# One tile's gate products on GpSimd, and gate weights and first chunks moved: hybrid short-conv and RG-LRU block

## Chip, cores and metric

The kernel runs on 8 cores of one Trainium2 chip, each core with its own part of the batch and no exchange between them. The metric is the device time in microseconds of the slowest core. The engines are TensorE (PE, with its weight loads PEld), VectorE (DVE), ScalarE (ACT), GpSimd (POOL) and SyncE (SP, which here only issues DMAs); "issue" of a transfer is by SyncE or GpSimd.

## What is computed

```python
h = rmsnorm(x, g_norm) * (1 + scale) + shift       # adaLN; scale, shift, gate from c
z = h @ w_in                                       # sc_b, sc_c, sc_v, sc_g, rg_v, rg_g, m_a, m_b
u = conv3(sc_c * sc_v)
y_a = (sc_b * u * silu(sc_g)) @ sc_w_out           # mixer A
v = conv4(rg_v)
r, i = sigmoid(v @ w_a + b_a), sigmoid(v @ w_x + b_x)   # block-diagonal, 16 heads of 80
a = exp(-8 * r * softplus(-lam))
hr = scan(a, sqrt(1 - a * a) * (i * v))            # h_t = a_t h_(t-1) + b_t
y_b = (hr * silu(rg_g)) @ rg_w_out                 # mixer B
merged = sigmoid(m_a + b0) * y_a + sigmoid(m_b + b1) * y_b
out = rmsnorm(x + gate * (merged @ w_out), g_final)
```

Batch 16, sequence 2048, model width 1024, recurrent width 1280; the output is float32.

## The kernel before

A core has two sequences, cut into 8 tiles of 512 frames (0 to 3 and 4 to 7). Channels lie on the partitions, in chunks of 128, frames along the row, so each product with weights is 8 or 10 matmuls of 128x128 by 128x512 into one of 8 PSUM banks, which are taken in turn.

The work is a list of items, a letter with tile and chunk. `P` squares and normalises 128 frames of input (into a buffer of bf16 rows), `T` turns them to hT (for tiles 0 and 1 by TensorE, from tile 2 on by four transposing DMAs from SyncE's queue and eight scalings of ScalarE, L971). `A` and `B` (chunks 0 to 7) are the projections of mixer A, `R` (chunks 0 to 9) those of mixer B's input and gate, `G` the block-diagonal gates of a chunk with the scan behind it. `G` needs the chunk's own bf16 copy and half chunks of its neighbours, which VectorE copies (`cm_copy`, L1260). `Z` are the merge gates, `Y` the projections of both mixers for one output chunk (mixer A's half at L890, mixer B's at L896, which needs all ten products of scanned state and gate of the tile), `V` the two halves of the adaLN gate rows (L905), `O` the output projection (L910) of 128 frames, `L` the load of x for the residual. In the text Z0.6 is item Z, tile 0, chunk 6. Tiles 0 and 1 are worked together (the strings `OPEN` and `PAIR`), tile 2 starts while they end, and from tile 3 on a fixed pattern repeats.

`Plan` takes this list and works out banks, semaphore counts and, in `place_pieces`, in which of five ring slots (and three buffers lent at the start: a half of `prg`, `merged`, `rowsb`) each 1 MB piece of weights is kept. A piece is loaded when its turn in the order of first use has come and a slot is free. In the first pass over the weights the loads are casts from float32, issued by GpSimd (L1557); SyncE saves the bf16 piece to DRAM (L1626) and reloads it in later passes (L1616). Slot 3 holds `merged` of tile 1 for a while, slot 4 mixer A's output of tile 1.

Each engine runs its own program. TensorE follows the list; for the other four a string in `ORDERS` gives the order, one letter for one operation, and the n-th use of a letter takes the n-th item of its kind. Waits are counts of semaphores. An engine is in order: what waits holds up all behind it, on GpSimd and SyncE also the DMAs.

The product of scanned state and gate, `prg_mul`, runs on VectorE (L1303, letter `o`), for tile 2 on GpSimd (L1492, letter `y`). It frees the scan's buffer (three in turn) and the gate's (six in turn). Other names of the text: `x_square` (L956) and `x_norm` (L1151) of `P`; `v_taps` (L1234, three taps of the conv); `ya_mul` (L1310) and `yb_mul` (L1318), VectorE's products of `Y`; `zb_tanh` (L1100), ScalarE's tanh of `Z`, which frees a bank; `gate_half`, `keep_rows` (L1638) and `spread_rows` (L1643), which halve the gate rows, store them and spread them to all partitions. Three buffers for x rows go round: the gate rows have one of them, and tile 2's third load of x takes it over when the store of the gate rows has landed.

Of the kernel before, what the change touches and what calls it, by code (L numbers as in the profile page):

```python
# [87 lines left out]
def near_of(j):  # L88
# [6 lines left out]
        "xxxx234xhhxxxhhcgcgcgcgvrsvrwscwgcgtievrfsvwrscwtiegfqctigefvrsvrwscwtiegfqctigefvrsvrwscwtiegfqctigefvrsvrwscwtiegfqcti"  # L95
        "gefvrstievrfsqcwwgvrsvwrstieafbtiwefqvrsabtiwefvrstiecfwqgabvrstiewfabvrstiewfqvrstieabwfxxvrstiewfaqtbeiftiefaqbabxxaba"
        "babhhhahbhhhhoaobvrswvrsowxabotieaxbxfabvrscwgvrstiewfqvsrcogwtixvrsecfwgtievrfsqcwgtievrsfcwgtievrsfqcwghtivreshcfhwhgh"
        "htiehfcqhtigeitfesfvrqsvrabwvroswowabtievrfsowtievrfsqabtiwefvrsawbtievrsfqwtiaebfvrstiewfqvrsabtiwexfxvrsawbtiefqtiabix"
        "txeceffguqcughhhhhhhhcogucogucougcougcugcugvrsvrwsawbvrsawbtievrsfwtievrfsqabtiwefvrsawbtievrsfqwtiabefvrstiewfqvrsabtix"
# [7 lines left out]
        "10xnxnx4nxn25hxnhxnxndxfndfhffhdffdffpgpugbubpgubpgubvsvsccpgubpgubivscvspciugbmmzpozugboivsvcscpiugbmmzpozugboivsvsccpi"  # L107
        "ugbmmzpozugboivsvcscpiugbmmzpozugboivsivsmmpczcugbvszcsooviiycYmmzvsozcyoiYvsipcumbgzmozvsyociYvsyciYmmzvsozicyoYxxvsGcn"
        "nimmzyoYzGioiHmmzzooyYyxYnxnyYyYyYyYttttONOyNYvsttcvsttOcxnNyOYNixnyxYnyYvscpgubvstictmmzzsvpgcOuibxNsvpncgubivsmmpzzgui"
        "bvspccgubivsmmpzczguibvspcugbipmuzbmgziistvmmzsztttvcvOsyNYcOcNittvsyYOciNvsmmzyozYciovscivsyYmczmoizovsycYimmzvsozycoiY"  # L110
        "xxnvsncyiYmmzzooyiixYnxnpgubmmpzuzgbt0otoaTapOgNutbtaTpOgNutbtaTpOuNgbttaTpOuNgbapugbap1ugbavsvsccyYvscivsyYcivsmmzyozYc"
        "iovscivsyYmczmoizovsycYimmzvsozyxocnYixvsnciyYmmzzooiyixYnxnpugbmmzpzuogbttoaaTOpNgutbtaTpOgNutbtaTpOgNutbtaTpOuNgbapugb"
        "apugbavsvsccyYvscivsyYcivsmmzyozYciovscivsyYmczmoizovsycYimmzvsozycoiYxxnvsncyiYmmzzooyiiYxnpxungbmpzumgbtzotoaaOtNpgtup"
        "bguObtNtaapOgNutbtapOgNubpaugbapugbavsvsccyYvscivsyYcivsmmzyozYciovscivsyYmczmoizovsycYimmzvsozycoiYxxnvsncyiYmmzzooyiix"
# [1655 lines left out]
```

## Time and profile before

| | us |
|---|---|
| median of 3 runs | 1476.63 |
| lowest and highest of them | 1442.35, 1538.66 |
| the profiled execution's own time | 1440.02 |
| its span, slowest core (core 2) | 1438.3 |
| spans of the 8 cores | 1432.2 to 1438.3 |
| TensorE busy, core 2 | 1386.5 |

The profile is of one execution; its times are read on core 2, in us from the start of the span. A timeline row is the start, the length, the engine, the line, the operation and the tiles, written as output<-inputs, and in brackets how long the engine was idle before it and what ended that. A wait is put down to the producer that came last. Matmuls overlap, so a group of sixteen that reads 3.62 us moves the next one by 3.45.

### The profile page before, as it was taken

How to read it: one execution, taken by the hardware profiler on the slowest of the kernel's cores; microseconds unless marked ns; L12 is line 12 of the kernel's file. 1: busy time of each engine (PE TensorE's matmuls, PEld its weight loads, DVE VectorE, ACT ScalarE, POOL GpSimd, SP SyncE). 2: the span in 40 equal slices, each digit the busy share in tenths (PEclk: the TensorE clock that was granted, in tenths of full speed). 3: DMA queues.
4: the chain of work that ended last, by engine and by line, in shares of the span. 5: the costliest groups of instructions: out<-in, count | busy, mean ns of one | idle time of the engine just before them, and what ended most of it. 6: DMA issues, size and time to landing. Idle time of an engine off the chain costs nothing.

```text
span 1438.3 us, 23603 instructions; the slowest of 8 cores (1432.2 to 1438.3 us)
## 1 busy us (share of the span) xinstructions
PE 1386.5 (96%) x6544; PEld 631.0 (44%) x6544; DVE 1005.9 (70%) x1476; ACT 858.2 (60%) x1285; POOL 405.2 (28%) x627
## 2 busy tenths in 40 slices
...
GB/s 207 167 214 230 212 207 194 181 209 209 200 195 224 140 149 236 182 218 188 123 150 208 209 272 172 143 213 203 156 152 178 205 205 156 126 145 166 194 94 74
DMA packets 72168, 262.74 MB, mean 183 GB/s; under 512 B 30180, under 2 KB 30308, under 8 KB 52328
## 3 DMA queue, kind: packets, MB, share of 16 engines
...
q8 instruction: 56, 0.92, 0.3%
...
## 4 chain that ended last, share of the span: by engine, by line
PE 87%; DVE 4%; DMA 4%; issue 2%; ACT 1%; POOL 1%; DVEq 0%; SPq 0%; ACTq 0%; POOLq 0%
PE bank L803 58%; PE bank L896 9%; PE bank L910 8%; PE bank L890 7%; DMA prg_s<-wall 3%; PE bank L876 2%; PE bank L867 2%; DVE vbuf_s L1234 1%; PE bank L838 1%; DMA xb_s<-x 1%; DMA ring_s<-wm 1%; DVE ubuf_s L1194 0%; DVE gx_s L1289 0%; DVE gx_s L1272 0%; POOL ubuf_s L1514 0%
## 5 line engine op out<-in xcount | busy, mean ns | idle before, releaser
L803 PE MATMUL bank<-hT_s,ring_s 128*128 128x512 bf16 x4016 | 888.0, 380 | 6.8 <-ACT gbuf_s L1100 2.3
L803 PEld LDWEIGHTS bank<-hT_s,ring_s 128*128 128x128 bf16 x4016 | 392.8, 98 | 483.6 <-issue 12.5
L1234 DVE SCALAR_TENSOR_TENSOR vbuf_s<-rbuf_s,cst_s,vbuf_s 128x512 f32<-128x512 f32 x240 | 196.7, 820 | 77.2 <-ACT rbuf_s L1003 59.9
L896 PE MATMUL bank<-prg_s,ring_s 128*128 128x512 bf16 x610 | 141.6, 379 | 0.0
L1470 POOL TENSOR_TENSOR merged_s<-ubuf_s,gbuf_s 128x512 bf16<-128x512 f32 x56 | 81.9, 1463 | 176.6 <-DVE gbuf_s L1318 161.2
L980 ACT ACTIVATE pbuf_s<-bank 128x512 f32<-128x512 f32 x64 | 38.1, 595 | 151.6 <-PE bank L803 126.2
L1017 ACT ACTIVATE vbuf_s<-bank,cst_s 128x512 f32<-128x512 f32 x80 | 62.0, 775 | 72.8 <-PE bank L803 69.1
L1289 DVE TENSOR_TENSOR_SCAN gx_s<-gx_s,hst_s 128x512 f32<-128x512 f32 x80 | 102.3, 1288 | 0.2
L890 PE MATMUL bank<-pa_s,ring_s 128*128 128x512 bf16 x432 | 102.1, 379 | 0.0
L910 PE MATMUL bank<-wout_s,merged_s 128*128 128x512 bf16 x448 | 100.6, 379 | 0.0
L896 PEld LDWEIGHTS bank<-prg_s,ring_s 128*128 128x128 bf16 x610 | 59.7, 98 | 72.0
L1093 ACT ACTIVATE ubuf_s<-bank,prm_s 128x512 f32<-128x512 f32 x64 | 44.0, 687 | 73.1 <-PE bank L803 73.0
L1310 DVE SCALAR_TENSOR_TENSOR ubuf_s<-ubuf_s,bank 128x512 f32<-128x512 f32 x64 | 43.6, 682 | 59.4 <-PE bank L890 58.7
L1045 ACT ACTIVATE vb_s<-vbuf_s 128x512 bf16<-128x512 f32 x80 | 50.2, 629 | 58.1 <-DVE vbuf_s L1234 56.4
L1272 DVE SCALAR_TENSOR_TENSOR gx_s<-gx_s,vbuf_s 128x512 f32<-128x512 f32 x80 | 63.7, 802 | 27.6 <-ACT gx_s L1063 27.3
L1279 DVE TENSOR_TENSOR gx_s<-gx_s 128x512 f32<-128x512 f32 x80 | 66.5, 863 | 17.3 <-ACT gx_s L1086 16.9
L1185 DVE TENSOR_TENSOR pbuf_s<-bank,pbuf_s 128x512 f32<-128x512 f32 x64 | 43.9, 686 | 44.4 <-PE bank L803 39.2
L1194 DVE SCALAR_TENSOR_TENSOR ubuf_s<-pbuf_s,prm_s,ubuf_s 128x512 f32<-128x512 f32 x64 | 51.0, 797 | 27.8 <-ACT ubuf_s L987 19.6
L1457 POOL COPY hst_s<-gx_s 128x1 f32<-128x1 f32 x80 | 36.5, 457 | 113.1 <-DVE gx_s L1289 111.8
L1318 DVE SCALAR_TENSOR_TENSOR gbuf_s<-gbuf_s,bank 128x512 f32<-128x512 f32 x64 | 43.7, 683 | 34.1 <-PE bank L896 33.8
L1054 ACT ACTIVATE gx_s<-bank,prm_s 128x512 f32<-128x512 f32 x80 | 54.9, 686 | 20.8 <-PE bank L876 16.3
L910 PEld LDWEIGHTS bank<-wout_s,merged_s 128*128 128x128 bf16 x448 | 43.8, 98 | 52.9
(157 smaller groups left out, 1782.2 us busy)
## 6 DMA issues: line engine op xcount, KB each, us to landing
ring_s<-wsc SPq DMA_DIRECT2D x82, 1024.0 KB, 6.0
ring_s<-wsc SPq DMA_DIRECT2D x50, 1088.0 KB, 5.8
...
ring_s<-wm POOLq DMA_DIRECT2D x8, 1088.0 KB, 12.7
ring_s<-wall POOLq DMA_DIRECT2D x8, 1024.0 KB, 40.9
wsc<-ring_s SPq DMA_DIRECT2D x8, 1024.0 KB, 19.3
wsc<-ring_s SPq DMA_DIRECT2D x6, 1088.0 KB, 11.1
```

The lines of the kernel that those rows point to most:

```text
L803: ins = e.matmul(bk[:, :], lhsT=ws[:, o:o + 128], rhs=hT[i % 2][:, kc, :], start=(kc == 0), stop=(kc == 7))
L890: ins = e.matmul(bk[:, :], lhsT=ws[:, o:o + 128], rhs=pa_of(i)[:, kc, :], start=(kc == 0), stop=(kc == 7))
L896: ins = e.matmul(bk[:, :], lhsT=ws[:, o:o + 128], rhs=prg[:, i % 2, kc, :], start=(kc == 0), stop=(kc == NRC - 1))
L910: ins = e.matmul(bk[:, :], lhsT=merged_of(i)[:, kc, s * 128:(s + 1) * 128], rhs=wout[:, kc, hh * 512:(hh + 1) * 512], start=(kc == 0), sto ...
L1017: e.activation(out=vbuf[:, n % 4, :], in_=bank_of("rv", n)[:, :], func=AF.Identity, scale=cst[:, C_RGW + 4 * j + 3:C_RGW + 4 * j + 4], bia ...
L1054: e.activation(out=trb[n % NG], in_=bank_of("gr", n)[:, :], func=AF.Tanh, scale=0.5, bias=par(Q_RBA + j)).then_inc(sems["tr_tanh"], 1)
L1194: e.scalar_tensor_tensor(out=ub[:], in0=pb[:, 1:1 + TT], scalar=par(Q_SCW + 3 * j + 1), in1=ub[:], op0=ALU.mult, op1=ALU.add).then_inc(sem ...
L1234: e.scalar_tensor_tensor(out=v_, in0=rb_[:, t:t + TT], scalar=cst[:, C_RGW + 4 * j + t:C_RGW + 4 * j + t + 1], in1=v_, op0=ALU.mult, op1=A ...
L1272: e.scalar_tensor_tensor(out=tib[n % NG], in0=tib[n % NG], scalar=1.0, in1=vbuf[:, n % 4, :], op0=ALU.add, op1=ALU.mult).then_inc(sems["ti ...
L1279: e.tensor_tensor(out=tib[n % NG], in0=tib[n % NG], in1=trb[n % NG], op=ALU.mult).then_inc(sems["ti_root"], 1)
L1289: e.tensor_tensor_scan(out=trb[n % NG], data0=ab[n % NG], data1=tib[n % NG], initial=hst[:, j:j + 1], op0=ALU.mult, op1=ALU.add).then_inc( ...
L1470: e.tensor_tensor(out=merged_of(i)[:, j, :], in0=ubuf[u][:], in1=gbuf[u][:], op=ALU.add).then_inc(sems["merge"], 1)
```

## The change

Four things are changed. `PRG_POOL` now has tile 0 as well, so tile 0's ten products are GpSimd's. In `PAIR` the second half of the gate rows (V1) moves from ahead of G9 of tile 1 to behind Y6 of tile 0, and the first two recurrent chunks of tile 2 (R0@2, R1@2) move between the first output projections. `place_pieces` refuses slot 3 to the first recurrent piece of tile 2. The strings of `ORDERS` are written anew up to about the middle of the run. All lines below the second edit have numbers higher by 2.

```diff
-PRG_POOL = (2,)
+PRG_POOL = (0, 2)
...
 ORDERS = {
...
     "SP": (
-        "xxxxc1111sssssxssssssrsrsssxxrrsssksxxxbgxtrxrrxxooxsrorxxosrrrxxxrroxrrrrtrrrrrxxroorxrrorrrrrrrrxxrrxtrxrxroxroxroxror"
+        "xxxxc1111sssssssssrsrssssxsrxrsxsksgxxxsrtbrxrxxoxxsoxxrrsorrroxxrrrxrxortrrrrrrrxoxorxrorrrrrrrrxrrxtrrrxoxxrxroxroxror"
...
-PAIR = ("r3 g0 Z0 g1 Y0 r4 Z1 g2 Y1 r5 g3 a7 b7 Z2 r6 g4 Y2 Z3 r7 g5 Y3 r8 g6 Z4 Y4 r9 g7 V0 Z5 g8 Y5 V1 g9 P0@2 P1@2 Z6 Y6 z4 "
-        "y4 P2@2 P3@2 z5 Z7 y5 T0@2 Y7 T1@2 L0 L1 z6 T2@2 y6 T3@2 z7 y7 O0 O1 L2 L3 z0 y0 R0@2 O2 R1@2 O3 z1 y1 G0@2 z2 y2 z3 "
-        "y3 ")
+PAIR = ("r3 g0 Z0 g1 Y0 r4 Z1 g2 Y1 r5 g3 a7 b7 Z2 r6 g4 Y2 Z3 r7 g5 Y3 r8 g6 Z4 Y4 r9 g7 V0 Z5 g8 Y5 g9 P0@2 P1@2 Z6 Y6 V1 "
+        "z4 y4 P2@2 P3@2 z5 Z7 y5 T0@2 Y7 T1@2 L0 L1 z6 T2@2 y6 T3@2 z7 y7 O0 R0@2 O1 R1@2 L2 L3 z0 y0 O2 z1 y1 O3 G0@2 z2 "
+        "y2 z3 y3 ")
...
             if k >= NSLOT:
                 return key in LEND[k]
+            if k == MERGED_1 and key == ("R", 2, 0):
+                return False
```

TensorE, from Y1.7's second half on, before: L910 is O, L890 and L896 are a Y, the three groups at L803 here Z1.0, R2.0 and R2.1.

```order
L896 MATMUL bank<-prg_s,ring_s 128x512 x10
L910 MATMUL bank<-wout_s,merged_s 128x512 x32
L803 MATMUL bank<-hT_s,ring_s 128x512 x16
L890 MATMUL bank<-ring_s 128x512 x8
L896 MATMUL bank<-prg_s,ring_s 128x512 x10
L803 MATMUL bank<-hT_s,ring_s 128x512 x16
L910 MATMUL bank<-wout_s,merged_s 128x512 x16
L803 MATMUL bank<-hT_s,ring_s 128x512 x16
```

And now:

```order
L898 MATMUL bank<-prg_s,ring_s 128x512 x10
L912 MATMUL bank<-wout_s,merged_s 128x512 x16
L805 MATMUL bank<-hT_s,ring_s 128x512 x16
L912 MATMUL bank<-wout_s,merged_s 128x512 x16
L805 MATMUL bank<-hT_s,ring_s 128x512 x32
L892 MATMUL bank<-ring_s 128x512 x8
L898 MATMUL bank<-prg_s,ring_s 128x512 x10
L912 MATMUL bank<-wout_s,merged_s 128x512 x16
```

Here L805 is R2.0, then R2.1 with Z1.0. The sixteen matmuls of R2.0 stand ahead of O0.1 instead of behind Y1.0, those of R2.1 right behind O0.1.

SyncE, from the store of the gate rows (grow<-xb_s) on, before: xb_s<-x are loads of x, hT_s<-sgb_s the transposes of tile 2, rowsb_s<-grow the spread.

```order
L1638 DMA grow<-xb_s 2x1024 [waits gate_half]
L1626 DMA wsc<-ring_s 128x4352 [waits d_cast1]
L1606 DMA xb_s<-x 128x1024 [waits d_grow]
L1606 DMA xb_s<-x 128x1024 [waits x_norm] x2
L1643 DMA rowsb_s<-grow 128x2048 [waits yb,d_save7]
L1648 DMA rowsb_s<-rows 128x1024
L1606 DMA xb_s<-x 128x1024 [waits x_norm]
L1634 DMA_TRANSPOSE hT_s<-sgb_s 128x8x128 [waits mb,x_norm]
L1634 DMA_TRANSPOSE hT_s<-sgb_s 128x8x128 x3
L1616 DMA ring_s<-wsc 128x4352 [waits yb,d_save2]
```

And now:

```order
L1640 DMA grow<-xb_s 2x1024 [waits gate_half]
L1628 DMA wsc<-ring_s 128x4352 [waits d_cast1]
L1650 DMA rowsb_s<-rows 128x1024 [waits yb,d_save7]
L1608 DMA xb_s<-x 128x1024 [waits d_grow]
L1608 DMA xb_s<-x 128x1024 [waits x_norm] x2
L1628 DMA wsc<-ring_s 128x4352 [waits d_cast0]
L1618 DMA ring_s<-wsc 128x4096 [waits yb,d_save2,d_save6]
L1636 DMA_TRANSPOSE hT_s<-sgb_s 128x8x128 [waits mb,x_norm]
L1636 DMA_TRANSPOSE hT_s<-sgb_s 128x8x128 x3
L1645 DMA rowsb_s<-grow 128x2048
L1618 DMA ring_s<-wsc 128x4352 [waits yb,d_save1]
```

The spread went from ahead of the transposes to behind them, the reload for tile 2's first chunks came ahead of them, and a save stands behind the x loads.

ScalarE, from tile 2's first gate on, before: L1054 is a gate's tanh, L1093 and L1100 those of a Z, L956 a square of tile 3's x rows.

```order
L1054 ACTIVATE gx_s<-bank0,prm_s 128x512
L1063 ACTIVATE gx_s<-bank1,prm_s 128x512
L1073 ACTIVATE gx_s<-gx_s,prm_s 128x512
L1093 ACTIVATE ubuf0_s<-bank2,prm_s 128x512
L956 ACTIVATE merged_s,stat_s<-xb2_s 128x1024
L1100 ACTIVATE gbuf0_s<-bank3,prm_s 128x512
L956 ACTIVATE merged_s,stat_s<-xb0_s 128x1024
```

And now (here L1056, L1095, L1102 and L958):

```order
L1056 ACTIVATE gx_s<-bank0,prm_s 128x512
L1065 ACTIVATE gx_s<-bank1,prm_s 128x512
L1075 ACTIVATE gx_s<-gx_s,prm_s 128x512
L1102 ACTIVATE gbuf0_s<-bank3,prm_s 128x512
L1095 ACTIVATE ubuf0_s<-bank2,prm_s 128x512
L958 ACTIVATE merged_s,stat_s<-xb2_s 128x1024
L1082 ACTIVATE gx_s<-gx_s,prm_s 128x512
L1095 ACTIVATE ubuf1_s<-bank6,prm_s 128x512
```

The tanh that frees bank 3 stands ahead of the square of tile 3's rows instead of behind it.

## Rows read from the trace of the kernel before

**Rows 1.** The cores: span in us, mean granted TensorE clock.

```profile
core 2: 1438.3 us, clock 0.989
...
core 5: 1432.2 us, clock 0.989
```

**Rows 2.** The page, part 1: busy us, share of the span, instructions.

```profile
PE 1386.5 (96%) x6544; PEld 631.0 (44%) x6544; DVE 1005.9 (70%) x1476; ACT 858.2 (60%) x1285; POOL 405.2 (28%) x627
```

**Rows 3.** TensorE's waits, all: waited for, us in total, times, longest.

```profile
PE bank L827 <- DVE sgb_s L1151: 14.9, 1, 14.9
...
PE bank L876 <- DVE cmb_s L1260: 2.5, 2, 1.4
PE bank L803 <- ACT gbuf_s L1100: 2.3, 1, 2.3
...
PE bank L803 <- DMA ring_s<-wm: 2.0, 1, 2.0
PE bank L803 <- ACT hT_s L971: 1.6, 1, 1.6
```

**Rows 4.** TensorE's timeline: start, us, instructions, [idle before <-releaser].

```profile
217.83 2.32 PE L896 MATMUL bank<-prg_s,rowsb_s 128*128 128x512 bf16 x10
...
297.23 5.30 PE L803 MATMUL bank<-hT_s,ring_s 128*128 128x512 bf16 x16 [2.00 <-DMA ring_s<-wm]
...
342.94 7.07 PE L910 MATMUL bank<-wout_s,merged_s 128*128 128x512 bf16 x32
...
357.19 3.62 PE L803 MATMUL bank<-hT_s,ring_s 128*128 128x512 bf16 x16
```

**Rows 5.** GpSimd's timeline at 283 to 296 us.

```profile
284.68 2.11 POOL L1557 DMA_DIRECT2D ring_s<-wm  x1 [3.10 <-PE bank L905]
```

**Rows 6.** The page, part 6: DMA issues, KB each, median us to landing.

```profile
ring_s<-wm POOLq DMA_DIRECT2D x8, 1088.0 KB, 12.7
ring_s<-wall POOLq DMA_DIRECT2D x8, 1024.0 KB, 40.9
```

**Rows 7.** Two stretches: length, busy by engine (x), granted clock, DMA share, GB/s.

```profile
60.00:217.00 157.00, 154.50 (x716) 69.74 (x715) 133.75 (x184) 97.53 (x150) 65.62 (x107) 1.00 0.98 212
298.00:300.00 2.00, 2.00 (x7) 0.68 (x5) 1.13 (x2) 1.19 (x2) 0.00 (x0) 0.50 0.97 148
```

**Rows 8.** Groups by shape, GpSimd, whole run: busy us, mean ns.

```profile
L1492 POOL TENSOR_TENSOR prg_s<-gx_s,sgb_s 128x512 bf16<-128x512 f32 x10 | 13.8, 1379 | 3.9 <-DVE gx_s L1289 3.9
```

**Rows 9.** Groups by shape, VectorE, 60 to 300 us.

```profile
L1303 DVE TENSOR_TENSOR prg_s<-gx_s,sgb_s 128x512 bf16<-128x512 f32 x18 | 12.7, 712 | 0.0
```

**Rows 10.** ScalarE's timeline at 339 to 343 and 394 to 399 us.

```profile
339.90 2.92 ACT L971 ACTIVATE hT_s<-hT_s,prm_s 128x512 bf16<-128x512 bf16 x4
...
396.21 1.06 ACT L956 ACTIVATE merged_s<-xb_s 128x1024 bf16<-128x1024 f32 x1 [14.33 <-DMA xb_s<-x]
```

**Rows 11.** SyncE's timeline: its DMA issues near 300 and 387 us.

```profile
299.24 0.24 SPq L1638 DMA_DIRECT2D grow<-xb_s  x1
...
308.36 1.35 SPq L1606 DMA_DIRECT2D xb_s<-x  x2
...
387.29 0.86 SPq L1606 DMA_DIRECT2D xb_s<-x  x2
```

**Rows 12.** VectorE's timeline at three places.

```profile
171.79 2.46 DVE L1234 SCALAR_TENSOR_TENSOR vbuf_s<-rbuf_s,cst_s,vbuf_s 128x512 f32<-128x512 f32 x3
...
214.97 1.28 DVE L1303 TENSOR_TENSOR prg_s<-gx_s,sgb_s 128x512 bf16<-128x512 f32 x2
...
311.77 0.69 DVE L1310 SCALAR_TENSOR_TENSOR ubuf_s<-ubuf_s,bank 128x512 f32<-128x512 f32 x1 [2.17 <-PE bank L890]
```

**Rows 13.** The timeline at 421 to 430 us, VectorE and GpSimd.

```profile
423.18 1.92 POOL L1492 TENSOR_TENSOR prg_s<-gx_s,sgb_s 128x512 bf16<-128x512 f32 x1 [2.07 <-DVE gx_s L1289]
...
424.53 3.91 DVE L1234 SCALAR_TENSOR_TENSOR vbuf_s<-rbuf_s,cst_s,vbuf_s 128x512 f32<-128x512 f32 x3
...
425.77 1.26 POOL L1492 TENSOR_TENSOR prg_s<-gx_s,sgb_s 128x512 bf16<-128x512 f32 x1
```

More of the change, by code:

```diff
@@ L94 @@
     "ACT": (
[L95 to L99, printed above, removed]
+        "xxxx234xhhxxxhhcgcgcgcgvrrvwsswcgcgtievrfsvwrscwtiegfqcteigvrsrvsfwctwiefgqcteifrgvsrvwscwtiefgqctgeifrvvsrwcwsitegfqcit"
+        "egfvrsitevrfsqcwwgrvsvrtisweabtefwifqvrsatbwefvrisitcefqgawvbrteswfibavrsitewfqvrsitwebfaxxrvsteifwaqibtetiaeffqababxabx"
+        "baahhbhhhhhhbvrsworovawsbaboxotiebaxfabxvrcswrgvstiewfqsvcrgotwiesxvrcwgfitrvesfqctgerivwcswfgteivrfsqcgthivsrhwefchwhgh"
+        "htichefhqtvigietfsresfqvrvraowbsowwabviterfsoitwevrfsaqtwbefvisratiwevrbsfqwtaierbvftseiwfqvrsatibwexxfvrsaiwbteftqbaiei"
+        "xxctfgefuqcughhchhhgohhuhcogucougcougcugcugvrsvrwsawbvrsawbtievrsfwtievrfsqabtiwefvrsawbtievrsfqwtiabefvrstiewfqvrsabtix"
         "wexfvrsawbtiefqtiabixtxeecffugqcughhhhhhhhocgucogucogucougcugcugvrsvrwsawbvrsawbtievrsfwtievrfsqabtiwefvrsawbtievrsfqwti"
@@ L106 @@
     "DVE": (
[L107 to L114, printed above, removed]
@@ new lines @@
+        "oyimmzozGoyHYYyxnxyYnYYyyYttvstctONvOtYscytONNyttxnYiONxnxynyYvYspcubgvstticmmzzvspgcOuibxNvspncguvbimmspzzguibvspccguiv"
+        "bmmspzzubgvcispgcuibpmuzbmgizsitvmmzsztttvcOvyYsNcOcNittvsYOyicNvsmmzzoYyicvoscivysmmYzcoizovsicyYmmzvosyzcoiYxxnvsnciYy"
+        "mmzzooyiixYnxnpgumbmpzuozgob0tatTaOpgutNbtaTpOgNutbtaTpOuNgbttaTpOuNgbapugbap1ugbavsvsccyYvscivsyYcivsmmzyozYciovscivsyY"
+        "mczmoizovsycYimmzvsozyxocnYixvsnciyYmmzzooiyixYnxnpugbmmzpzuogbttoaaTOpNgutbtaTpOgNutbtaTpOgNutbtaTpOuNgbapugbapugbavsvs"
```

20 lines of the change are left out of this document (12 added, 8 removed).

## The prediction

> **What bounds the kernel now.** First the spans of the cores [rows 1]: the slowest runs 1438.3 us and core 5, in the same execution, 1432.2; the execution's own time is 1440.0, so 1.7 us lie around the span. That is 2.4 under the lowest of the three runs shown (1442.35) and 36.6 under their median (1476.63); my sum is made against 1440.0. Then the busy time by engine [rows 2]: TensorE is busy 1386.5 us, 96% of the span, so 51.8 us are all that any change of order can touch, and this one removes no matmul. 2% is 29 us here, about what a measurement of this kernel can tell from no change. Then the table of TensorE's waits [rows 3]: the longest (14.9 us, for the first normalised rows) is in the start, where the change moves nothing. Four smaller ones lie where it does: 2.5 us for VectorE's copies of half chunks (L876 <- cmb), 2.3 for a bank that ScalarE's gate tanh frees, 2.0 for a piece of merge weights, 1.6 for hT. They sum to 8.4 us; that core 5 is 6 us shorter says that such waits are most of what tells the cores apart. Last I followed each of the four in the timelines, and asked what stands in front of the late instruction on its queue.
>
> **Merge piece 6 (gain 3.7).** Z0.6 of tile 0 starts at 297.23 after a wait of 2.0 us for a load that GpSimd issued at 284.68 [rows 4, 5]; a load of this kind takes 12.7 us (median, eight) [rows 6]. It could not leave earlier, because its slot was held by the first half of the gate weights until V0.0 was through. Its sixteen matmuls then took 5.30 us where the usual is 3.62: the granted clock was 0.50 at 298 to 300 [rows 7], the lower of the two levels (1.2 of 2.4 GHz), after TensorE had idled. Now this piece goes into the slot that is free once Y0.3 is done, some 18 us earlier, and the second gate half goes to slot 3 once R1.9 is done, at about 282. Its user V0.1 moves behind Y0.6, to about 300: 18 us for a transfer of 12.7. Gain 2.0 + 1.7 = 3.7; if the gate half were late, 0 (it cannot cost more than the same 2 to 4 us). Piece 7 now takes V0.0's slot; it still stands behind a merge on GpSimd, near 298, and with 12.7 us lands some 2 us before it is wanted: taken as nothing.
>
> **Half-chunk copies (gain 2.5).** Ten products leave VectorE, 0.71 us each there (mean of 18) and 1.38 on GpSimd, by tile 2's ten which already run there [rows 8, 9]. From 60 to 217 us VectorE is busy 133.8 of 157 us and GpSimd 65.6 [rows 7]: 7.1 us go from the first, 13.8 come to the second, which has 91 free. The copies that TensorE waited for stood in VectorE's queue behind such work, so each should come 1.3 us or more earlier; waits of 1.1 and 1.4 us close. Bounds: 0 to 2.5 gained.
>
> **The bank at A2.0 (gain 2.3).** ScalarE sat until 396.21 in front of a square of tile 3's input, with the tanh that frees the bank queued behind it [rows 10]. The square's x loads were issued at 387.29 [rows 11]: on SyncE's queue they stood behind the reload of A2.0. Now they stand ahead of it and of R2.1's reload, and the tanh of Z1.2 stands ahead of the square. Next late here is the bank of Y1.2: VectorE's product stands behind the second square's mean, and I find about 1.5 us of margin. Gain 2.3, bounds 1 to 2.3. The price of R2.1's reload going behind those loads is hidden by 2 us or more before R2.2.
>
> **hT of tile 3 (gain 1.6).** The wait is the last of the four [rows 3]. The last hT scaling now stands ahead of the pair of roots that was in its way. Bounds 0 to 1.6.
>
> **Tile 2's first chunks (cost 2.6).** In the old order O0.0 and O0.1 ran from 342.94 for 7.07 us and R2.0 started at 357.19; hT was complete at 339.90 + 2.92 = 342.8 [rows 4, 10], 14 us in hand. Now R2.0 follows O0.0. With 3.7 + 2.5 us gained ahead, O0.0 starts at 336.7 and R2.0 is wanted at 340.2. When is hT there? From the issue of tile 2's last x loads at 308.36 [rows 11] to the last scaling is 34.4 us of load, square, norm, four transposes and eight scalings, and nothing of it gets shorter. Those loads take the buffer of the gate rows, so they wait for the store of those (299.24 before [rows 11]), and that now comes after V0.1 in its new place, and on VectorE also behind Y1.4's product (311.77 [rows 12], less 6.2 = 305.6). Product and halving, 0.7 each, put the store at 307.0 and the loads at 308 to 309: as late as before. hT is then there at 342.8, and TensorE waits 342.8 - 340.2 = 2.6 us, on every core. Bounds: 0 (loads 2.6 us earlier, or the chain shorter) to 7 (a slower transfer, or the half clock after the wait for some us, 1.7 as above). The spread of the gate rows goes behind the transposes too; it lands near 343 and delays only VectorE's first products.
>
> **Contention (cost 1.0).** VectorE's three taps took 2.46 us at 171.79 and 3.91 at 424.53, where two GpSimd products ran (1.92 from 423.18, 1.26 from 425.77) [rows 12, 13]: 1.45 us longer, about one product's length. Ten products may thus take back from VectorE as much as they free, or 10 x (1.45 - 0.71) = 7.4 us more. Between 0 and 7.4 I take 1.0 on TensorE's path, since VectorE has 23 us free in the stretch and many of its operations read a bank. The Trainium skill, "SBUF — State Buffer", section "SBUF: two separate sides", has the pair of ports that VectorE and GpSimd share as an exclusive lock for the whole instruction, also against a VectorE operation with two SBUF inputs. The taps at 424.53 agree with it. By that rule every product costs VectorE its whole length when it meets such an operation: the rival below.
>
> Sum: 1440.0 - 3.7 - 2.5 - 2.3 - 1.6 + 2.6 + 1.0 = 1433.5 us. After 520 us the order is the same but for details, and TensorE waits nowhere there; I take nothing.
>
> **Rivals.** (1) Gains and losses cancel: the wait at R2.0 is 6 to 7 us instead of 2.6, or the half clock follows it; 1433.5 + 5.5 = 1439. For: the chain of 34 us has a transfer, four transposes and ScalarE in series, and SyncE must reload R2.0 before them. Against: 342.8 was reached with a crowded queue. (2) Slower: the lock. Each product on GpSimd stands in order with the halo copies and with the casts that feed TensorE, and the last two (G0.1, G0.0) stand right ahead of Y0.0's second half, which starts at 217.83 [rows 4]; VectorE did them from 214.97, in 1.28 together [rows 12], GpSimd needs 2.8. If the lock takes 7.4 us from VectorE, its copies come later, not earlier: the 2.5 turns into some 5 lost, Y0.0 waits 2, and with 2.6 at R2.0 the gains of 3.7 + 2.3 + 1.6 are gone: 1440.0 - 7.6 + 5 + 2 + 2.6 = 1442, up to 1446 with a slow clock. It decides from where VectorE's 23 free us are used up in the pieces between chunks; the trace speaks for it by one pair of rows. (3) Over 2% slower: a product that waits for its scan holds back a load of weights on the same queue past its margin, again and again: ten products by 3 us make 1440 + 30 = 1470. Against: these loads land 40.9 us after their issue (median of eight) where one without a queue ahead takes 12.7 [rows 6], so some 28 us of backlog lie in front of most, and a late issue goes into that. (4) The products change nothing and only the merge piece is gained: 1436, in the forecast's range.
>
> **Chances.** Forecast with (4), 1428 to 1437: 0.55. (1): 0.20. (2): 0.18. (3): 0.05. Over 2% faster: 0.02, since 8.4 us of waits and 1.7 of clock are all there is. So faster 0.02, within 2% 0.92, slower 0.06. Low end 1440.0 - 10.1 (all gains, no cost) - 1.9 (the small spread of the slowest core) = 1428. The high end must hold (1) and (2), 1446; and as the median of the three runs shown stands 36.6 above the profiled time, a median of such runs of the changed kernel may too: 1433.5 + 36.6 = 1470.
>
> **What would show it.** Right: no wait for merge weights and no stretch at half clock near 295; a new wait of TensorE of 2 to 3 us for hT near 340, on all cores; no 14 us idle of ScalarE near 385; half-chunk waits under 1 us. VectorE's taps longer wherever a GpSimd product runs. Wrong: a wait at Y0.0 for products, half-chunk waits over 3 us, or any wait of more than 3 us ahead of 340.

## The result and the profile after

The changed kernel takes 1448.25 us (median of 7 runs, 1445.97 to 1449.14), the kernel before 1443.17 beside it. The ratio is 1.0035, 95% interval 1.0025 to 1.0045: some 5 us slower, where 6.5 us faster were forecast. The profiled execution took 1445.97 us. In some executions the cores of one die run at a lower granted clock, whatever the kernel: ratios here are over executions without that, and four of the runs below have none and are read on cores 5 and 7, of the die that did not slow down.

The spans of the cores and the busy time of the slowest (its page) answer to [rows 1] and [rows 2].

```profile
core 1: 1444.0 us, clock 0.989
...
core 5: 1444.4 us, clock 0.995
core 6: 1436.7 us, clock 0.990
```

```profile
PE 1389.7 (96%) x6544; PEld 632.1 (44%) x6544; DVE 1009.2 (70%) x1466; ACT 857.1 (59%) x1285; POOL 408.9 (28%) x637
```

TensorE does the same matmuls and is busy 3.2 us longer than in [rows 2]: some of them ran at a lower clock. Its table of waits on core 5 (in us, times, longest) answers to [rows 3]:

```profile
PE bank L815 <- DMA ring_s<-wada: 15.9, 3, 9.7
PE bank L829 <- DVE sgb_s L1153: 14.9, 1, 14.9
PE bank L878 <- DVE cmb_s L1262: 7.2, 2, 3.7
PE bank L840 <- DMA prg_s<-wall: 5.0, 1, 5.0
PE bank L829 <- DVE merged_s L1153: 2.3, 1, 2.3
PE bank L805 <- DMA ring_s<-wsc: 1.1, 1, 1.1
```

The waits for merge weights, for the gate tanh's bank and for hT are gone. The wait for half-chunk copies, which was to vanish, went from 2.5 to 7.2 us (5.3 to 7.6 on the eight cores), in two places. This is TensorE's timeline there (start, length, line, tiles, idle before it and its cause): G0.6 with the projections behind it, and G1.1 with Y0.0 behind it.

```profile
136.72 1.01 PE L878 MATMUL bank<-cmb_s,wg_s 128*128 128x512 bf16 x2 [3.46 <-DVE cmb_s L1262]
137.53 9.57 PE L805 MATMUL bank<-hT_s,rowsb_s 128*128 128x512 bf16 x32
...
227.22 0.59 PE L878 MATMUL bank<-cmb_s,wg_s 128*128 128x512 bf16 x2 [3.71 <-DVE cmb_s L1262]
227.65 3.36 PE L892 MATMUL bank<-pa_s,rowsb_s 128*128 128x512 bf16 x8
230.81 2.57 PE L898 MATMUL bank<-prg_s,rowsb_s 128*128 128x512 bf16 x10
```

Behind each wait the matmuls are slow: 32 took 9.57 us where 32 usually take 7.07; eight took 3.36 and ten 2.57 where 1.89 and 2.32 are usual. The windows of core 5 (length, busy us and count of each engine, granted clock) show the lower of the two levels, 1.2 of 2.4 GHz, right after TensorE had stood idle:

```profile
138.00:142.00 4.00, 4.00 (x11) 1.42 (x10) 3.03 (x6) 3.55 (x7) 2.79 (x8) 0.50 1.00 251
228.00:230.00 2.00, 2.00 (x7) 0.63 (x5) 1.50 (x2) 1.91 (x3) 0.04 (x1) 0.50 1.01 200
```

So the first stall costs 3.5 + 0.4 + 2.5 = 6.4 us on this core and the second 3.7 + 1.5 + 0.2 = 5.4, the waits that were there before included. What made the copies late? VectorE's and GpSimd's timelines on core 5, first at G0.6, then at G1.1:

```profile
131.79 3.33 DVE L1236 SCALAR_TENSOR_TENSOR vbuf_s<-rbuf_s,cst_s,vbuf_s 128x512 f32<-128x512 f32 x3
135.15 1.43 DVE L1262 COPY cmb_s<-vb_s 64x512 bf16<-64x512 bf16 x1
...
222.69 1.27 DVE L1291 TENSOR_TENSOR_SCAN gx_s<-gx_s,hst_s 128x512 f32<-128x512 f32 x1
223.88 0.66 DVE L1267 SCALAR_TENSOR_TENSOR sgb_s<-sgb_s,bank 128x512 f32<-128x512 f32 x1
224.57 2.50 DVE L1262 COPY cmb_s<-vb_s 64x512 bf16<-64x512 bf16 x2
```

```profile
131.58 1.27 POOL L1481 TENSOR_TENSOR ring_s<-ubuf_s,gbuf_s 128x512 bf16<-128x512 f32 x1
134.35 0.76 POOL L1559 DMA_DIRECT2D ring_s<-wall  x1 [1.50 <-DMA wsc<-ring_s]
135.13 1.27 POOL L1494 TENSOR_TENSOR prg_s<-gx_s,sgb_s 128x512 bf16<-128x512 f32 x1
...
224.40 2.54 POOL L1494 TENSOR_TENSOR prg_s<-gx_s,sgb_s 128x512 bf16<-128x512 f32 x2
```

A copy of 64x512 takes 0.29 us where GpSimd is quiet. Here one took 1.43 beside a product of 1.27, and a pair took 2.50 beside two products of 2.54 together: they began 0.02 and 0.17 us after the products and ended 0.18 and 0.13 us behind them. The taps ahead took 3.33 beside another GpSimd product (L1481, mixer A's output for `Y`, in the text the product for `pa`), which GpSimd has in the kernel before too.

So at the second place the copies lost 1.9 of the 3.71 us (a pair takes 0.61), at the first 1.14 of 3.46. On core 1, where TensorE waited longest (3.87), the copy took its 0.29 us; there the taps took 4.85, beside the `pa` product and one of tile 0's, some 1.5 more than the 3.33 above, and VectorE had earlier stood idle for 2.67 us for an operation of GpSimd that was queued behind a late load. The run in place, below, comes back to this.

To see all places at once, take the starts of items from TensorE's timeline. From one item to the next (the same items lie between in both orders) the mean of cores 1, 3, 5 and 7 (whose matmul records are complete in all of these profiles) is, in us, and the difference to before, each from one execution:

```
stretch        before   after   behind   only   2 back  16-col  in place  first  two there  halved
G0.8 to G0.5    31.14   +3.43   +0.79   +1.48   +1.08   -0.63    +1.32    +0.54    +0.47    +4.21
G0.5 to G0.0    54.24   -0.83   -0.64   +0.83   -0.29   -1.57    -0.89    -0.85    -0.85    -1.54
Z0.0 to G1.3    23.31   +6.98   +3.10   +1.32   +6.45   +0.62    +1.79    +1.21    +5.17    +4.41
Y0.5 to Z1.4    14.87   -0.87   -0.87   +0.59   -0.87   -0.87    -0.87    -0.87    -0.87    -0.87
O0.0 to Z1.2    36.26   +0.00   +0.00   +0.00   +0.00   +0.03    +0.00    +0.00    +0.00    +0.00
R2.2 to R2.9    75.18   -0.82   -0.68   +1.30   -0.70   -0.60    -0.61    -0.67    -0.88    -0.81
G2.9 to R3.2    19.93   -1.80   -1.80   +0.00   -1.80   -1.80    -1.80    -1.80    -1.80    -1.80
R3.2 to R4.2   178.28   +1.29   +0.32   -0.00   +1.66   +1.33    +0.57    +0.16    +0.42    +1.99
R4.2 to O7.3   738.58   +0.03   -0.00   +0.00   +0.00   +0.00    -0.00    +0.24    +0.00    +0.00
```

("behind" to "halved" are experiments below.) The second stall loses 7.0 us, and every core has a wait of 3.7 there. The first loses 3.4 on the mean, but 0.9 and 2.0 on cores 3 and 7, and 4.8 and 6.1 on cores 1 and 5. The gains are 0.9 + 0.8 + 1.8, and 0.8 between the stalls. A new loss of 1.3 lies in tile 3. The start differs by up to 3 us from execution to execution (K1.3 began at 57.8 to 62.3 us in all of these kernels), so of the profiled 6.1 us between the spans, 3.1 are start (61.4 against 58.3); the timed ratio, over many runs, is the measure.

### The profile page after: what moved, and what is told of

Same layout as the page of the kernel before. It is cut to its first block, busy times and chain, and to the rows that moved or that the text cites. A ratio compares the mean times of both kernels' runs of the same rounds, so it can differ in the third digit from the quotient of the medians.

```text
span 1444.4 us, 23591 instructions; the slowest of 8 cores (1436.7 to 1444.4 us)
## 1 busy us (share of the span) xinstructions
PE 1389.7 (96%) x6544; PEld 632.1 (44%) x6544; DVE 1009.2 (70%) x1466; ACT 857.1 (59%) x1285; POOL 408.9 (28%) x637
## 4 chain that ended last, share of the span: by engine, by line
PE 88%; DMA 5%; DVE 4%; issue 2%; POOL 1%; ACT 0%; DVEq 0%; POOLq 0%; SPq 0%; ACTq 0%
PE bank L805 59%; PE bank L898 9%; PE bank L892 8%; PE bank L912 7%; DMA ring_s<-wada 3%; PE bank L878 2%; PE bank L869 2%; DVE vbuf_s L1236 1%; DMA wsc<-ring_s 1%; DMA ring_s<-wsc 1%; PE bank L840 1%; POOL ubuf_s L1516 0%; DVE ubuf_s L1196 0%; DVE cmb_s L1262 0%; DMA xb_s<-x 0%
## 5 line engine op out<-in xcount | busy, mean ns | idle before, releaser
L805 PE MATMUL bank<-hT_s,ring_s 128*128 128x512 bf16 x4016 | 886.1, 379 | 1.8 <-DMA ring_s<-wsc 1.1
L805 PEld LDWEIGHTS bank<-hT_s,ring_s 128*128 128x128 bf16 x4016 | 392.6, 98 | 476.5 <-issue 3.6
L1236 DVE SCALAR_TENSOR_TENSOR vbuf_s<-rbuf_s,cst_s,vbuf_s 128x512 f32<-128x512 f32 x240 | 200.6, 836 | 72.1 <-ACT rbuf_s L1005 50.2
L1019 ACT ACTIVATE vbuf_s<-bank,cst_s 128x512 f32<-128x512 f32 x80 | 61.9, 774 | 71.3 <-PE bank L805 67.6
L1095 ACT ACTIVATE ubuf_s<-bank,prm_s 128x512 f32<-128x512 f32 x64 | 43.8, 685 | 74.2 <-PE bank L805 71.2
L1196 DVE SCALAR_TENSOR_TENSOR ubuf_s<-pbuf_s,prm_s,ubuf_s 128x512 f32<-128x512 f32 x64 | 54.9, 857 | 39.1 <-ACT ubuf_s L989 22.1
L1274 DVE SCALAR_TENSOR_TENSOR gx_s<-gx_s,vbuf_s 128x512 f32<-128x512 f32 x80 | 60.0, 754 | 26.6 <-ACT gx_s L1065 26.4
L1187 DVE TENSOR_TENSOR pbuf_s<-bank,pbuf_s 128x512 f32<-128x512 f32 x64 | 44.0, 687 | 39.4 <-PE bank L805 35.7
L1056 ACT ACTIVATE gx_s<-bank,prm_s 128x512 f32<-128x512 f32 x80 | 54.9, 686 | 26.9 <-PE bank L878 24.9
L1438 POOL COPY haloA_s<-pbuf_s 128x2 f32<-128x2 f32 x64 | 21.8, 342 | 160.1 <-DVE pbuf_s L1187 159.8
```

The costliest lines, as they stand in the source:

```text
L805: ins = e.matmul(bk[:, :], lhsT=ws[:, o:o + 128], rhs=hT[i % 2][:, kc, :], start=(kc == 0), stop=(kc == 7))
L1019: e.activation(out=vbuf[:, n % 4, :], in_=bank_of("rv", n)[:, :], func=AF.Identity, scale=cst[:, C_RGW + 4 * j + 3:C_RGW + 4 * j + 4], bia ...
L1056: e.activation(out=trb[n % NG], in_=bank_of("gr", n)[:, :], func=AF.Tanh, scale=0.5, bias=par(Q_RBA + j)).then_inc(sems["tr_tanh"], 1)
L1196: e.scalar_tensor_tensor(out=ub[:], in0=pb[:, 1:1 + TT], scalar=par(Q_SCW + 3 * j + 1), in1=ub[:], op0=ALU.mult, op1=ALU.add).then_inc(sem ...
L1236: e.scalar_tensor_tensor(out=v_, in0=rb_[:, t:t + TT], scalar=cst[:, C_RGW + 4 * j + t:C_RGW + 4 * j + t + 1], in1=v_, op0=ALU.mult, op1=A ...
L1274: e.scalar_tensor_tensor(out=tib[n % NG], in0=tib[n % NG], scalar=1.0, in1=vbuf[:, n % 4, :], op0=ALU.add, op1=ALU.mult).then_inc(sems["ti ...
```

## Experiments

The first four ran together on one chip. Theory 1: the products on GpSimd lengthen VectorE's copies and taps. The rivals: another edit costs the time, or GpSimd's queue does.

**All products back, each right behind its scan.** `PRG_POOL` is (2,) again in effect, and tile 0's ten letters `y` go from GpSimd's order as `o` to VectorE's:

```diff
-PRG_POOL = (0, 2)
+def prg_on_pool(i, j):
+    return i == 2
-    "DVE": ... vpmzmsucbgcvszscvcii ...
+    "DVE": ... vpmzomsucbgcvszoscvcii ...
```

(`z` scan, `o` product, `s` the sum at L1267, `c` half-chunk copies at L1262. The lines of this kernel, and of all those below with `prg_on_pool`, are 5 higher than the changed kernel's: L1272 and L1267. The edits of GpSimd's string are left out here.)

> The changed kernel with tile 0's ten products given back to VectorE, each right behind its scan; every other edit of the change stays. Theory 1 (the products on GpSimd hold VectorE's half-chunk copies and taps up, and TensorE stalls 3.5 us and then runs at half clock, at about 137 and 227 us): the 7.2 us of waits for the copies fall under 3 us, the waits for wm, gbuf and hT stay away, and the time falls under the kernel before: 1436 to 1440 us (0.995 to 0.998 of before). Rival A (another part of the change, such as the new order of ScalarE and VectorE or the moved loads, costs the time): it stays at 1446 to 1449 us. Rival B (products cost all, the rest gains nothing): 1443 us, as before.

1.0005 (0.9993 to 1.0016) of before, 1441.76 us. The products cost the change 3.0 parts in a thousand, 4.3 us, so rival A falls; but the rest gained nothing in sum. The column "behind" says where: Z0.0 to G1.3 still takes 3.1 more. VectorE's timeline there on core 1:

```profile
213.39 1.27 DVE L1296 TENSOR_TENSOR_SCAN gx_s<-gx_s,hst_s 128x512 f32<-128x512 f32 x1
214.84 0.69 DVE L1310 TENSOR_TENSOR prg_s<-gx_s,sgb_s 128x512 bf16<-128x512 f32 x1 [0.17 <-DVE gx_s L1296]
215.45 0.68 DVE L1272 SCALAR_TENSOR_TENSOR sgb_s<-sgb_s,bank 128x512 f32<-128x512 f32 x1
216.16 0.61 DVE L1267 COPY cmb_s<-vb_s 64x512 bf16<-64x512 bf16 x2
```

Here a product of 0.69 us (with 0.17 of wait) and a sum of 0.68 stand between the scan and the copies; before, the copies followed the scan. My own placing had kept part of the stall.

**Only the products.** The kernel before with `PRG_POOL = (0, 2)` and the ten letters moved to GpSimd, each behind the copy that keeps its scan's end.

> The kernel before with only the ten products of tile 0 moved to GpSimd, each right behind the copy that keeps its scan's end; nothing else of the change. Theory 1: half-chunk waits of TensorE grow from 2.5 us to 5 us or more, and the time grows by 4 to 10 us against before (1447 to 1453 us). Rival A (other parts cost the time): within 2 us of before, 1442 to 1445 us. If the products help where nothing else is changed: under 1441 us.

1.0027 (1.0017 to 1.0037), 1445.03 us: slower by 4 us, at the low edge of theory 1, with 5.3 us of half-chunk waits on core 1. The products alone, in the order of before, do harm. But they don't make the stall at G1.1: column "only" has 1.3 there and not 7.0. In this order only one product runs beside the two copies on GpSimd, and the pair took 1.71 us and not 2.50. The big stall takes the products and the new order together.

**Only the last two back.** As the first experiment, for chunks 1 and 0 alone (`return i == 2 or i == 0 and j > 1`).

> The changed kernel with only the last two of tile 0's products (chunks 1 and 0) given back to VectorE. Theory 1: the stall near 227 us (3.7 us, then some 2 to 2.5 us of half clock) goes, that near 137 us stays: 1442 to 1444 us, 4 to 6 us under the changed kernel. Rival (the loss is spread over all products, by GpSimd's queue and longer taps): two of ten products give back a fifth, 1 to 2 us: 1446 to 1447 us.

1.0033 (1.0020 to 1.0046), 1446.27 us: as the changed kernel. By this the forecast of theory 1 fell: Z0.0 to G1.3 still loses 6.5. A part has the reason just shown, the product ahead of the copies on VectorE. But VectorE's order there is that of the first experiment, which lost 3.1; the other 3.4 come with the eight earlier products on GpSimd. TensorE's timeline on core 3 has a wait for the sum that the first experiment has not, and the lower clock behind:

```profile
220.10 0.59 PE L874 MATMUL bank<-vb_s,wg_s 128*128 128x512 bf16 x2 [1.36 <-DVE sgb_s L1272]
223.39 1.01 PE L883 MATMUL bank<-cmb_s,wg_s 128*128 128x512 bf16 x2 [2.70 <-DVE cmb_s L1267]
224.20 3.62 PE L897 MATMUL bank<-pa_s,rowsb_s 128*128 128x512 bf16 x8
```

The stall near 137 us, which was to stay, was small here (1.1 on the mean), though the kernel is the changed one up to that point: it comes and goes between executions.

**Short products.** Tile 0's products over 16 of 512 columns, in the same place of GpSimd's queue. The kernel leaves out the other 496 columns, so its output is not the right one; five fills ahead of 45 us, not shown, put zeros there:

```diff
-            e.tensor_tensor(out=prg[:, i % 2, j, :], in0=trb[n % NG], in1=sgb[:, n % NSG, :], op=ALU.mult)
+            c = slice(0, 16 if i == 0 else TT)
+            e.tensor_tensor(out=prg[:, i % 2, j, c], in0=trb[n % NG][:, c], in1=sgb[:, n % NSG, c], op=ALU.mult)
```

> The changed kernel, with each of tile 0's ten products on GpSimd over 16 of its 512 columns only (496 columns of each are left out and hold zeros, which five fills on GpSimd ahead of 45 us put there). Their place in GpSimd's queue and all their waits stay; only their length falls from 1.27 us to under 0.3. If the length counts (the engines' shared way to SBUF is held for the whole of an instruction): the copies take 0.3 to 0.6 us again, both stalls go, and the time is within 2 us of the kernel with all products back on VectorE. If the order of the queue counts (saves and fills behind a product that waits for its scan): both stalls stay and the time is within 2 us of the changed kernel, 1446 to 1448 us.

0.9965 (0.9952 to 0.9978), 1436.74 us: against the changed kernel 1.0035 / 0.9965 = 1.0070, 10 us, for the length of ten instructions. It is not within 2 us of the first experiment but 5 us under it, as that one has the products on VectorE and this one has them nowhere. What core 5 waits for from 100 us on:

```profile
PE bank L805 <- DVE gbuf_s L1206: 0.7, 1, 0.7
PE bank L878 <- DVE cmb_s L1262: 0.5, 1, 0.5
PE bank L805 <- DMA ring_s<-wsc: 0.3, 1, 0.3
```

The next four have no ratio; what follows is read on cores 5 and 7.

**All products back in place**: as the first experiment, but each where the kernel before has it, so that VectorE's order at G1.1 reads `zscoov`.

> As the run with all ten products back on VectorE (1.0005 of before), but each product stands where the kernel before has it, the last two behind the two half-chunk copies of G1.1 and not between the scan and those copies. If that run lost its gain there (TensorE waited 2.5 us for the copies at 217 us, and Z0.0 to G1.3 took 3.1 us more than before): this stretch takes what it took before (23.3 us) and the time falls 3 us under that run, 1437 to 1439 us, 0.997 to 0.998 of before. If the new order of VectorE and ScalarE costs the time in another way: it stays at 1441 us.

Z0.0 to G1.3 took 1.8 more than before and not 0; 1.3 less than in the first experiment.

**The last two in place**, the other eight on GpSimd:

> Eight of tile 0's ten products on GpSimd as in the change, the last two (chunks 1 and 0) on VectorE, behind the two half-chunk copies of G1.1, where the kernel before has them. Lock theory: Z0.0 to G1.3 takes 23.3 to 24 us again (30.3 in the changed kernel), the stall at 137 us stays (+3.4 us over before), and the time is 1440 to 1442 us, some 6 us under the changed kernel. Rival (GpSimd's other work there, the product for pa, lengthens the taps ahead of the copies as much): 26 us or more for the stretch and 1443 us or more.

Z0.0 to G1.3 took 4.3 and 5.2 us more than before, so the rival was nearer: with the two products away, there were still waits of 1.4 for the sum and 1.8 for the copies, with taps of 4.10 us beside the `pa` product in front of them. The stall near 134 us stayed (2.2 us of wait). The loss at G1.1 is not the work of the last two products alone: the eight ahead of them make it 2.5 to 3.4 longer than in the kernel in place on the same cores.

**A busy queue with little data.** As the short products, with two powers over 128x1 ahead of each:

```diff
+            if i == 0:
+                for k in (500, 502):
+                    e.tensor_tensor(out=prg[:, 0, j, k:k + 1], in0=scr[:], in1=mhalf[:], op=ALU.pow)
             c = slice(0, 16 if i == 0 else TT)
```

> As the run with products over 16 columns (0.9965 of before; 496 columns of each product of tile 0 are left out), with two powers of 128x1 ahead of each short product on GpSimd, some 1.1 us together. GpSimd's queue is then about as long occupied by each item as in the changed kernel, but moves next to no data. If what counts is that the queue is held (saves, fills and casts come later): both stalls come back and the time is 1446 us or more. If what counts is access to SBUF by a long tensor instruction: the time stays within 2 us of 1437 us, and VectorE's copies and taps take 0.3 and 2.5 us beside the powers. If any instruction of GpSimd holds VectorE off, whatever it moves: the copies beside the powers take up to 0.8 us, and the time lies between.

GpSimd, then VectorE, on core 5 at G1.1:

```profile
215.30 1.86 POOL L1500 TENSOR_TENSOR prg_s<-scr_s,mhalf_s 128x1 bf16<-128x1 f32 x2
217.13 0.22 POOL L1502 TENSOR_TENSOR prg_s<-gx_s,sgb_s 128x16 bf16<-128x16 f32 x1
```

```profile
212.48 2.38 DVE L1292 TENSOR_TENSOR_SCAN gx_s<-gx_s,hst_s 128x512 f32<-128x512 f32 x1
214.79 0.66 DVE L1268 SCALAR_TENSOR_TENSOR sgb_s<-sgb_s,bank 128x512 f32<-128x512 f32 x1
215.47 0.61 DVE L1263 COPY cmb_s<-vb_s 64x512 bf16<-64x512 bf16 x2
```

The queue is held 1.86 us by the powers (1.10 where VectorE leaves them alone, at 134 us), and the two copies beside them take 0.61, their usual. But at 134 us on core 5 a single copy beside them took 0.69 (0.76 on core 7) for 0.29:

```profile
134.77 0.69 DVE L1263 COPY cmb_s<-vb_s 64x512 bf16<-64x512 bf16 x1 [0.18 <-ACT vb_s L1048]
133.99 1.10 POOL L1500 TENSOR_TENSOR prg_s<-scr_s,mhalf_s 128x1 bf16<-128x1 f32 x2
```

That is what was expected if any instruction of GpSimd can hold VectorE off; with 0.55 us for one power it holds it for little. The stall at G0.6 is gone (G0.8 to G0.5 took 31.0 and 30.4 us), at G1.1 1.8 us are left, of which 1.1 is Y0.0's wait for the last product itself, now late. A queue that is held as long does not bring the stall at G1.1 back. The spans of these cores, 1433.9 and 1436.2, lie above those of the short products (1428.2 and 1432.3) and far under those of the changed kernel (1444.4 and 1442.5); 1.2 of the difference is at G1.1, some 1.5 to 2 are start.

**A load moved up.** As the products in place; on SyncE's queue the merge weights of Z2.2 go ahead of two stores (`xoxor` becomes `xroxo`).

> As the run with all products back in place, and one load moved up: the merge weights of Z2.2 are issued on SyncE's queue ahead of the stores of O1.1 and O1.2 and not behind them. In the changed kernel and in its variants TensorE waits 0.6 to 2.7 us for this piece on some cores (R3.2 to R4.2 took 178.3 us on every core before, up to 182.9 since), because tile 3 starts 1.8 us earlier against the stores. Theory: the load is issued 2 to 4 us earlier, R3.2 to R4.2 takes 178.3 us on all cores, and the slowest core gains 1 to 3 us: 1435 to 1437 us, 0.995 to 0.997 of before. Rival (the transfer is slow, not late): the same waits, the same time as the run in place.

A miss. The wait for the weights is gone, but R3.2 to R4.2 took 2.0 and 3.5 us more than before. Core 7, TensorE's timeline and then VectorE's:

```profile
533.84 0.59 PE L874 MATMUL bank<-vb_s,wg_s 128*128 128x512 bf16 x2 [2.40 <-DVE ring_s L1345]
```

```profile
532.41 1.29 DVE L1345 TENSOR_TENSOR ring_s<-bank,rowsb_s 128x512 f32<-128x512 f32 x2 [4.21 <-DMA out<-ring_s]
```

VectorE waits there for a store to land, as the next output's buffer is that store's. With the load in front the stores end later; TensorE's wait has moved from the load to VectorE. That tile 3, which now starts 1.8 us earlier, has slack for neither is an inference.

The last four ran together and have ratios.

**In place, again.**

> The kernel of the run in place once more (all ten products on VectorE, each where the kernel before has it), for its time on another chip; its first run was disturbed. On undisturbed cores it took 1.8 us more than before from Z0.0 to G1.3 and less at Z0.6, G2.9 and R3.0. Theory: 0.997 to 0.999 of before, 2 to 3 us under the run with each product right behind its scan (1.0005).

0.9988 (0.9978 to 0.9998), 1440.22 us; column "in place". Inside the expectation. But a stall at G0.6 is here too, with no product of tile 0 on GpSimd: on core 5 TensorE waited 3.65 us (G0.8 to G0.5: 35.7 us, 31.0 to 31.6 on cores 1, 3 and 7). Its timeline, then two of VectorE's rows and one of GpSimd's:

```profile
135.15 0.59 PE L883 MATMUL bank<-cmb_s,wg_s 128*128 128x512 bf16 x2 [3.65 <-DVE cmb_s L1267]
114.87 1.68 DVE L1201 SCALAR_TENSOR_TENSOR ubuf_s<-pbuf_s,prm_s,ubuf_s 128x512 f32<-128x512 f32 x1 [3.43 <-POOL ubuf_s L1521]
134.72 0.29 DVE L1267 COPY cmb_s<-vb_s 64x512 bf16<-64x512 bf16 x1
113.16 0.78 POOL L1564 DMA_DIRECT2D ring_s<-wall  x1 [7.46 <-PE bank L810]
```

The copy took its 0.29 us. What was late is a load of weights on GpSimd: GpSimd stood 7.46 us in front of it, the operation behind it came late, VectorE waited 3.43 us for that and never caught up. On core 3 the same load left 2.9 us earlier against G0.8, and VectorE waited 0.75. In the changed kernel, too, the two cores with the large first stall are those whose load left last, 3.9 us behind the start of G0.8 against 0.8 to 3.1 on the others. So the first row of the table mixes the products with this load, and what of it is the products' stays open beyond the 1.1 us at the copy and the 1.5 at the taps shown above.

**Only the last two on GpSimd** (`return i == 2 or i == 0 and j < 2`):

> The changed kernel with eight of tile 0's ten products on VectorE and only the last two (chunks 1 and 0) on GpSimd. Lock theory: these two stand beside the two copies ahead of Y0.0, so Z0.0 to G1.3 takes 5 to 7 us more than before, as in the changed kernel, while G0.8 to G0.5 costs at most 1 us; time 1443 to 1446 us. Rival (the eight earlier ones fill VectorE's and GpSimd's time ahead of it and so make the copies late; the run with the last two in place still lost 4.3 to 5.2 us there): the stretch takes at most 2.5 us more and the time is 1438 to 1441 us.

1.0010 (1.0000 to 1.0019), 1442.40 us. The place behaves as the lock theory says: +5.2 us at G1.1, with a wait of 3.54 for the copies, and +0.5 ahead. The time lies at the theory's lower edge. Over the kernel in place, two products cost 0.0022; the other eight make up the rest to 1.0035, 0.0025.

**Halved products**: the same data in two instructions of 256 columns.

```diff
+            if i == 0:
+                c = slice(0, 256)
+                e.tensor_tensor(out=prg[:, 0, j, c], in0=trb[n % NG][:, c], in1=sgb[:, n % NSG, c], op=ALU.mult)
+            c = slice(256 if i == 0 else 0, TT)
```

> The changed kernel with each product of tile 0 on GpSimd cut into two instructions of 256 columns, some 0.65 us each: the same data and nearly the same time of GpSimd, but every instruction half as long. If VectorE's copy waits for a whole instruction of GpSimd and then goes in between: copies beside products take up to 0.9 us and not 1.4 (2.5 for two), and the time falls by 2 to 4 us against the changed kernel, to 1444 to 1446 us. If GpSimd's next instruction follows before VectorE gets in, or the two share step by step: the same as the changed kernel, 1447 to 1449 us, or 1 us more for ten more instructions.

1.0009 (0.9999 to 1.0019), 1442.88 us: 0.0026 under the changed kernel, 3.7 us, as expected if the unit is the instruction. Core 1 at G1.1, VectorE and then GpSimd:

```profile
220.81 1.43 DVE L1262 COPY cmb_s<-vb_s 64x512 bf16<-64x512 bf16 x2
```

```profile
220.63 0.73 POOL L1496 TENSOR_TENSOR prg_s<-gx_s,sgb_s 128x256 bf16<-128x256 f32 x1
221.31 0.77 POOL L1498 TENSOR_TENSOR prg_s<-gx_s,sgb_s 128x256 bf16<-128x256 f32 x1
222.05 1.43 POOL L1496 TENSOR_TENSOR prg_s<-gx_s,sgb_s 128x256 bf16<-128x256 f32 x1
```

The two copies took 1.43 where they took 2.50, and GpSimd's next half product, beside VectorE's copy and taps, took 1.43 for 0.73. G0.6 was not helped in this profile (+4.2 on the mean, 4.18 of wait on core 1): on cores 1, 3 and 7 the load named above left 3.8 to 5.0 us behind G0.8. So the gain at G1.1 is the shown one.

**Copies first**: as in place, with `zscoov` as `zcsoov`, the order of before.

> As the kernel in place, with the two half-chunk copies of G1.1 on VectorE ahead of the sum that follows the scan (0.6 us), as in the kernel before. Theory: the wait of 1.6 us for these copies falls to 1.0 or less, Z0.0 to G1.3 takes 0.6 to 1.2 us less than in the kernel in place, and the time is 0.996 to 0.998 of before, the lowest of the kernels whose output is whole. Rival (the wait for the copies is set by the taps ahead, beside pa's product): no difference from the kernel in place.

0.9982 (0.9973 to 0.9991), 1438.31 us, 2.6 us under before: of the kernels that compute the whole output the fastest, if a little above the range expected; by the intervals it is not told apart from the kernel in place. Z0.0 to G1.3 takes 0.6 less than in place, and the wait is 1.05 on core 1:

```profile
216.10 0.59 PE L883 MATMUL bank<-cmb_s,wg_s 128*128 128x512 bf16 x2 [1.05 <-DVE cmb_s L1267]
```

The order in which the change puts the sum ahead of the copies thus costs its 0.6 us by itself. Of the 1.2 that the new order still loses there, 0.7 is in the taps ahead: 3.97 us beside the `pa` product, 3.27 before.

## Why the prediction was wrong

The direction was wrong: 1433.5 was forecast against 1440.0, and the change lost some 5 us (the range did hold the time). Rival 2, the lock, took place.

- **Contention (cost 1.0, bounds 0 to 7.4).** The step that failed. Full against short products differ by 10 us, outside my bounds. Against the same kernel with the products in place on VectorE the move costs 1.0035 - 0.9988 = 0.0047, 6.8 us, where this term and the next together said a gain of 1.5. I summed VectorE's lost time over ten products and set it against 23 us that it has free in the stretch. But it has none free just ahead of a copy that TensorE waits for, and I had bounded taps only, by [rows 13], not the copies. I also priced no half clock behind new waits, though [rows 4, 7] show one. Rival 2 had the copies nearly right, 5 us lost (the waits went from 2.5 to 7.2). Its 2 us of waiting at Y0.0 did not come, TensorE's table has no wait for a product; the 1.7 that Y0.0 lost are the lower clock.
- **Half-chunk copies (gain 2.5).** The sign was wrong, by the same mechanism: 5.3 to 7.6 us of waits in place of 2.5. The relief itself came where contention was all but taken away: the short products lie 0.9988 - 0.9965 = 0.0023, 3.3 us, under the products in place.
- **Merge piece (gain 3.7).** The mechanism was right. On core 2, from whose rows I worked, Y0.5 to Z1.4 took 17.9 us before and takes 14.0 in every kernel that has this order, on the cores read here. But cores 5 and 7 took 14.2 and 14.0 before: they had nothing to gain, and the mean gain is 0.9 (1.4 with cores 2 and 4). The slowest core's stalls were taken as the program's.
- **Bank at A2.0 (gain 2.3).** The wait is gone; ScalarE's idle time of 14.33 us of [rows 10] is too (the longest in ScalarE's timeline there is 5.52). Core 2 took 76.8 us from R2.2 to R2.9 before; the kernels with the new order take 74.3 to 75.1. Again some cores had it free before, so the mean gain is 0.8.
- **hT of tile 3 (gain 1.6).** Right, 1.80 on every core. Most of it came back as a wait ahead of Z2.2, where nobody waited before (put down to its weights on cores 0, 3 and 5, to ScalarE's L1019 on cores 1, 6 and 7): 0.9 to 1.5 us longer from R3.2 to R4.2 on the cores of the changed kernel, none to 4.6 on those of its variants. I had taken nothing from 520 us on.
- **Tile 2's first chunks (cost 2.6).** It did not come: O0.0 to Z1.2 is unchanged in the table. In the short-product kernel, where TensorE is earliest, ScalarE's timeline on core 2 ends the scalings at 336.38 + 4.33 = 340.7, and R2.0 starts at 341.48:

```profile
336.38 4.33 ACT L973 ACTIVATE hT_s<-hT_s,prm_s 128x512 bf16<-128x512 bf16 x6
```

The loads went out at 309.90, 1 us later than forecast, but the chain took 30.8 us and not the 34.4 I had copied from [rows 10, 11]. On core 5 of that kernel O0.0 started at 336.70, R2.0 at 340.16 and the loads at 308.58, all as forecast, and hT was complete at 338.25 and not at 342.8. The length of the chain is what failed; that some of it was ScalarE's place in its queue, which the new order improved, is argued and not shown.

That the mechanism is a shared way to SBUF held by whole instructions rests on four things shown: a copy ends 0.13 to 0.18 us behind the GpSimd product that began before it, beside short products the copies of the two stalls take within 0.1 us of their usual length, the halved product shortens two copies from 2.50 to 1.43, and GpSimd's instructions are lengthened too. The Trainium skill, "SBUF — State Buffer", section "SBUF: two separate sides", says this of the port pair of VectorE and GpSimd: whoever starts first has it for the whole instruction, and a VectorE operation in a 2-port performance mode falls under it as one with two SBUF inputs does. The traces agree, but for the powers over 128x1, beside which two copies kept their 0.61 in one place and one took 0.69 in another; I had used only its second half, for the taps, and the copy, one bf16 input at 0.29 us for 512 columns, is the victim that mattered at G1.1.

The loss of 7.0 at G1.1 splits so: the new order alone, with all products on VectorE, loses 1.8; the last two products alone add 3.4 (5.2 in all), the eight ahead of them alone 3.0 to 3.4 (columns "2 back" and "behind", and the sixth run against the fifth), and both together 5.2. On most cores the lower clock follows the stall in either case, which may be why they do not add up.

What stays open: what makes the load ahead of G0.6 late on some cores, and how much of that first stall is the products'; where the kernel with only the products loses its 4 us, as no single place has them; and whether the tile 3 wait can be had for nothing, as the one attempt moved it.
